# Per-query decay offsets as a third term of the QK matmul, and projection stages moved into the attention loop

**Trace summary.** One profiled execution on the slowest core, in us unless ns is written; L12 is line 12 of the kernel. 1 busy time (PEld: TensorE's weight loads), 2 busy tenths in 40 slices (PEclk: granted clock), 3 DMA queues, 4 the chain that ended last, 5 costly groups with the idle time before them and its releaser, 6 DMA issues.

```text
span 11682.3 us, 105578 instructions; the slowest of 8 cores (11639.7 to 11682.3 us)
## 1 busy us (share of the span) xinstructions
PE 8739.8 (75%) x30800; PEld 3213.9 (28%) x31264; DVE 2982.9 (26%) x6506; ACT 3650.5 (31%) x8129; POOL 125.1 (1%) x157
## 2 busy tenths in 40 slices
PE   6576777768777787787885858677777877878778
PEld 2122332313223132132232313232231322322312
DVE  2313232222322213123123232323222232221221
ACT  1213122241422514415412131413315134153262
POOL 2010000000000000000000000000000000000000
PEclk8586776859567586595595959577685865956856
DMA  9271221304023031040040404031130310301302
GB/s 171 42 160 46 98 68 57 110 5 139 23 67 100 0 123 43 18 136 14 32 130 29 133 13 139 23 104 63 46 120 1 119 47 28 130 9 61 106 1 70
DMA packets 382972, 823.96 MB, mean 71 GB/s; under 512 B 123856, under 2 KB 148560, under 8 KB 382416
## 3 DMA queue, kind: packets, MB, share of 16 engines
q1 hardware_dynamic: 264256, 773.09, 20.2%
q0 software_dynamic: 118160, 44.08, 3.7%
HBM read 783.52 MB, written 77.59 MB: 74 GB/s over the span
## 4 chain that ended last, share of the span: by engine, by line
PE 57%; ACT 15%; DVE 12%; issue 8%; DMA 5%; ACTq 1%; DVEq 0%; SPq 0%; POOL 0%; POOLq 0%
PE pb L202 56%; ACT Pp L222 9%; DVE nrm L235 4%; DVE cvt L235 3%; ACT nrm L222 2%; PE pt L210 1%; DMA xt<-x 1%; DVE hT L235 1%; ACT ytok L222 1%; ACT hb L222 1%; DVE hb L235 1%; DMA ringd<-wd 1%; DMA ring<-wgu 1%; DVE xt L235 1%; DMA ringd<-wscrd 1%
## 5 line engine op out<-in xcount | busy, mean ns | idle before, releaser
L202 PE MATMUL pb<-hT,ring 128*128 128x512 bf16 x13009 | 2987.5, 391 | 124.9 <-DMA ring<-wgu 57.8
L222 ACT ACTIVATE Pp<-pb,Bt 128x256 bf16<-128x256 f32 (+1 forms) x4352 | 1994.0, 465 | 626.3 <-PE pb L202 380.8
L202 PE MATMUL pb<-Pp,Vc 128*65 128x512 bf16 (+3 forms) x2304 | 1334.1, 579 | 1136.1 <-ACT Pp L222 865.6
L202 PEld LDWEIGHTS pb<-hT,ring 128*128 128x128 bf16 x13312 | 1326.7, 100 | 1774.8 <-issue 307.0
L202 PE MATMUL pb<-ringd,scr 128*128 128x512 bf16 x5535 | 1248.7, 384 | 117.4 <-DVE xt L235 56.0
L202 PE MATMUL pb<-scr,KT 64*128 64x512 bf16 (+3 forms) x2304 | 1293.6, 569 | 41.1 <-ACT nrm L222 27.2
L222 ACT ACTIVATE sg<-pb 128x512 f32<-128x512 f32 x704 | 420.3, 597 | 1984.8 <-PE pb L202 1981.9
L235 DVE TENSOR_TENSOR scr<-sg,pb 128x512 bf16<-128x512 f32 x704 | 483.7, 687 | 2137.6 <-PE pb L202 2069.0
L222 ACT ACTIVATE hb<-xt 128x1024 bf16<-128x1024 f32 x256 | 268.7, 1050 | 2360.1 <-DVE xt L235 2165.0
L202 PEld LDWEIGHTS pb<-Pp,Vc 128*65 128x65 bf16 x2304 | 301.8, 131 | 2122.5 <-issue 2118.5
L202 PE MATMUL pb<-ring,scr 64*128 64x512 bf16 (+1 forms) x1504 | 676.9, 627 | 128.1 <-DMA ring<-wscr 73.9
(11 more groups left out here) (96 smaller groups left out, 4167.2 us busy)
## 6 DMA issues: line engine op xcount, KB each, us to landing
ring<-wscr SPq DMA_DIRECT2D x900, 512.0 KB, 3.7
ringd<-wscrd SPq DMA_DIRECT2D x660, 256.0 KB, 2.7
xt<-x SPq DMA_DIRECT2D x64, 512.0 KB, 6.0
out<-ost SPq DMA_DIRECT2D x64, 512.0 KB, 2.7
wscr<-ring SPq DMA_DIRECT2D x60, 512.0 KB, 7.8
ring<-wgu POOLq DMA_DIRECT2D x88, 256.0 KB, 12.1
ring<-wscr SPq DMA_DIRECT2D x60, 256.0 KB, 3.8
ringd<-wd POOLq DMA_DIRECT2D x44, 256.0 KB, 5.5
```

The costliest lines, as they stand in the source:

```text
L202: r = e.matmul(o, l, rh, start=s0, stop=s1)
L222: return P.op("act", lambda e: e.activation(out, in_, func, **kw), reads, writes)
```

**Old kernel.**

- time before, median of 2 runs: 11766.98 us (11668.69 to 11865.26)
- the profiled execution's own time: 11683.91 us
- its span on the slowest core: 11682.3 us
- TensorE matmul, busy: 8739.8 us (75%)
- ScalarE, busy: 3650.5 us (31%)
- VectorE, busy: 2982.9 us (26%)
- exponentials, 128x256, 4096 of them: 1903.1 us, 471 ns each
- QK matmuls, 64x512, 1920 of them in the trace: 1145.0 us, 605 ns each
- PV matmuls, 128x512, 1920 of them: 1180.8 us, 615 ns each
- ScalarE function-table loads, 113: 145.0 us, 1283 ns each

**Computes.**

```python
def forgetting_attention(q, k, v, log_f):
    F = jnp.cumsum(log_f, axis=-1)
    ...
        s = jnp.einsum('bhqd,bhkd->bhqk', q_blk, k, preferred_element_type=jnp.float32) * scale
        s = s + (F_blk[..., :, None] - F[..., None, :])
        s = jnp.where(key_pos[None, :] <= q_pos[:, None], s, -jnp.inf)
        p = jax.nn.softmax(s, axis=-1)
        return jnp.einsum('bhqk,bhkd->bhqd', p.astype(v.dtype), v)
...
    qk_conv = jax.nn.silu(causal_depthwise_conv(jnp.concatenate([mq, mk], axis=-1), conv_w))
    ...
    ml_y = jax.nn.sigmoid(mo.astype(f32)) * merge_heads(head_rms_norm(ml_h, mlstm_out_norm))
```

**Change tried.** The bias is now measured from the end of all 512 queries, so that one exponential serves the block. What each of the four 128-query blocks has over that (times 8, to undo the scale of 0.125) is split into three bf16 pieces, laid out in rows 0, 32 and 64 of `D3`, and added to the logits by a second matmul of 65 rows into the same PSUM group; `sel3` holds ones in those three rows. Apart from that, four of the eight feature-major projection stages (the mLSTM's q and k, with convolution and SiLU) and two of the three token-major ones (the mLSTM's v and its output gate) go to the head of the `side` queue.

```diff
-            for cp in range(8):
+            def fm_stage(cp):
...
+            pre_side = []
+            for cp in range(8):
+                if cp < 4:
+                    fm_stage(cp)
+                else:
+                    pre_side.append(lambda cp=cp: fm_stage(cp))
+            def tm_stage(g):
...
+            tm_stage(0)
+            pre_side.append(lambda: tm_stage(1))
+            pre_side.append(lambda: tm_stage(2))
...
-            for hf in range(2):
-                qi = tile * 4 + 2 * hf + 1
-                dve(lambda e, hf=hf, qi=qi: e.scalar_tensor_tensor(
-                    Bt[:, hf, 0:qi + 1, :], Fcol[:, 0:qi + 1, :], -1.0,
-                    Cend[:, qi + 1:qi + 2, :].to_broadcast([128, qi + 1, 8]), ALU.mult, ALU.add),
-                    ("Fcol", "Cend"), ("Bt",))
+            qe = tile * 4 + 4
+            dve(lambda e: e.scalar_tensor_tensor(Bt[:, 0:qe, :], Fcol[:, 0:qe, :], -1.0,
+                                                 Cend[:, qe:qe + 1, :].to_broadcast([128, qe, 8]), ALU.mult, ALU.add),
+                ("Fcol", "Cend"), ("Bt",))
+            dve(lambda e: e.tensor_tensor(dl32[:, 0, :, :], Cend[:, qe - 3:qe + 1, :],
+                                          Cend[:, qe:qe + 1, :].to_broadcast([128, 4, 8]), ALU.subtract),
+                ("Cend",), ("dl32",))
+            dve(lambda e: e.tensor_scalar(dl32[:, 0, :, :], dl32[:, 0, :, :], 8.0, None, ALU.mult), ("dl32",), ("dl32",))
+            dve(lambda e: e.tensor_copy(dlb[:, 0, :, :], dl32[:, 0, :, :]), ("dl32",), ("dlb",))
...
-            side = deque()
+            side = deque(pre_side)
...
                 Ob = bank()
+                dsl = h % 2
+                for pc in range(3):
+                    dve(lambda e: e.tensor_copy(D3[32 * pc:32 * pc + 1, dsl, :].rearrange("p (i c) -> p i c", i=4),
+                                                dlb[32 * pc:32 * pc + 1, pc, :, h:h + 1].to_broadcast([1, 4, 128])),
+                        ("dlb",), (("D3", dsl),))
...
-                    mm_group([(pb[Sb][:, c0:T], KT[pr, c, kb * 128:(kb + 1) * 128], scr[pr, c, c0:T], True, True)],
-                             (("KT", c, kb // 4), ("scr", c)), (("pb", Sb),))
+                    mm_group([(pb[Sb][:, c0:T], KT[pr, c, kb * 128:(kb + 1) * 128], scr[pr, c, c0:T], True, False),
+                              (pb[Sb][:, c0:T], sel3[0:65, :], D3[0:65, dsl, c0:T], False, True)],
+                             (("KT", c, kb // 4), ("scr", c), ("D3", dsl)) + CONST, (("pb", Sb),))
...
-                    for hf in range(2):
-                        lo = max(c0, hf * 256)
-                        hi = (hf + 1) * 256
-                        if lo >= hi:
-                            continue
-                        act(Pp[:, pi, lo:hi], pb[Sb][:, lo:hi], AF.Exp,
-                            (("pb", Sb), "Bt"), (("Pp", pi),), bias=Bt[:, hf, kb, h:h + 1], scale=0.125)
+                    act(Pp[:, pi, c0:T], pb[Sb][:, c0:T], AF.Exp,
+                        (("pb", Sb), "Bt"), (("Pp", pi),), bias=Bt[:, kb, h:h + 1], scale=0.125)
```

More of the change, by code:

```diff
@@ L100, in build @@
     cf32_d = dram("cf32", [128, 5, 128], F32, "ExternalInput")
-    cbf_d = dram("cbf", [128, 2, 128], BF16, "ExternalInput")
+    cbf_d = dram("cbf", [128, 3, 128], BF16, "ExternalInput")
     NSLAB = 2 * NJ + 8 + 6 + 6
@@ L126, in build @@
     Cend = sb("Cend", [128, NKB + 1, 8], F32)
-    Bt = sb("Bt", [128, 2, NKB, 8], F32)
+    Bt = sb("Bt", [128, NKB, 8], F32)
+    D3 = sb("D3", [65, 2, T], BF16)
+    dl32 = sb("dl32", [128, 2, 4, 8], F32)
+    dlb = sb("dlb", [128, 3, 4, 8], BF16)
     Pp = sb("Pp", [128, 3, T], BF16)
@@ L144, in build @@
     cf32 = sb("cf32_s", [128, 5, 128], F32)
-    cbf = sb("cbf_s", [128, 2, 128], BF16)
+    cbf = sb("cbf_s", [128, 3, 128], BF16)
     ssq = sb("ssq", [128, 8], F32)
@@ L165, in build @@
     mask01 = cbf[:, 1, :]
+    sel3 = cbf[:, 2, :]
     NB = 6
@@ L264, in build @@
     dve(lambda e: e.memset(mV[:], 1.0), (), ("mV",))
+    dve(lambda e: e.memset(D3[:], 0.0), (), (("D3", 0), ("D3", 1)))
     CONST = ("const",)
@@ L378, in build @@
                     rel(B)
-            for g in range(3):
+            pre_side = []
[5 more added lines that the diff above has]
+            def tm_stage(g):
                 slots = []
@@ L427, in build @@
                 rel(B)
-            for hf in range(2):
-                qi = tile * 4 + 2 * hf + 1
-                dve(lambda e, hf=hf, qi=qi: e.scalar_tensor_tensor(
-                    Bt[:, hf, 0:qi + 1, :], Fcol[:, 0:qi + 1, :], -1.0,
-                    Cend[:, qi + 1:qi + 2, :].to_broadcast([128, qi + 1, 8]), ALU.mult, ALU.add),
-                    ("Fcol", "Cend"), ("Bt",))
+            qe = tile * 4 + 4
[7 more added lines that the diff above has]
+            dve(lambda e: e.tensor_copy(dlb[:, 0, :, :], dl32[:, 0, :, :]), ("dl32",), ("dlb",))
+            dve(lambda e: e.tensor_tensor(dl32[:, 1, :, :], dl32[:, 0, :, :], dlb[:, 0, :, :], ALU.subtract), ("dl32", "dlb"), ("dl32b",))
+            dve(lambda e: e.tensor_copy(dlb[:, 1, :, :], dl32[:, 1, :, :]), ("dl32b",), ("dlb",))
+            dve(lambda e: e.tensor_tensor(dl32[:, 1, :, :], dl32[:, 1, :, :], dlb[:, 1, :, :], ALU.subtract), ("dl32b", "dlb"), ("dl32b",))
+            dve(lambda e: e.tensor_copy(dlb[:, 2, :, :], dl32[:, 1, :, :]), ("dl32b",), ("dlb",))
             B = bank()
@@ L731, in make_consts @@
     cf[64, 4, 0:64] = EPS
-    cb = np.zeros((128, 2, 128), ml_dtypes.bfloat16)
+    cb = np.zeros((128, 3, 128), ml_dtypes.bfloat16)
     cb[:, 0, :] = np.eye(128).astype(ml_dtypes.bfloat16)
     cb[:, 1, :] = tri.astype(ml_dtypes.bfloat16)
+    cb[0, 2, :] = 1.0
+    cb[32, 2, :] = 1.0
+    cb[64, 2, :] = 1.0
     return cf, cb
```

**Forecast.** The prediction took TensorE at 1.2 GHz to bound the attention loop; 540 + 50 + 90 + 460 = 1140 us added, about 1000 taken for overlapping waits, giving 12,700 us, range 12,150 to 13,200.

**After the run.** The kernel now needs 8.8% more time.

| | before | after |
|---|---|---|
| median | 11890.28 us (10 runs) | 12902.08 us (11 runs) |
| span of the profiled execution, slowest core | 11682.3 us | 12758.4 us |

The kernel after takes 1.0881 times as long, with an interval of 1.0489 to 1.1274; by the two medians it is 8.5% more. Single times scatter, because in every kernel here some executions run their FFN stretches at a lower granted clock; the factor is taken over those that do not, and the stages are compared on core 0. The projections count from the end of TensorE's instruction before the first projection matmul to the start of the first gate matmul, the gates from there to the first QK, attention from the first QK to the end of the last PV, each summed over the 16 tiles.

What follows compares the result with a forecast made beforehand.

Steps and rivals of the forecast that it cites:

- The limit of the loop: Attention loop: TensorE limits it, ScalarE's busy time hides behind that; a full block goes from 1.215 to about 1.51 us.
- 0.30 us for each of 1792 full blocks, 540 us: Attention loop: the added 512-column matmul, priced at 0.43 us, lengthens 1792 full blocks by 0.30 us each, 540 us.
- the 0.09 us a block: Attention loop: removing one of two exponentials gives TensorE back at most its wait, 0.09 us a block.
- The diagonal, 50 us: Attention loop: the 512 narrower diagonal blocks add some 50 us.
- the copies, 90 us: In front of each head's first QK: three small copies add about 0.7 us x 128 = 90 us.
- The deferral, 70 us a tile against 41 saved: Projection stages moved into attention: about 41 us a tile saved in front, 70 us added in the loop; +460 us.
- The clock: Attention loop: the granted clock decides, and is expected to stay at 0.50, 1.2 GHz.
- The case on the other side: Attention loop: third matmul closes TensorE's gaps, 2.4 GHz granted, block about 0.95 us, kernel near 11,200 us; faster by over 2%: 0.10.

Runs made afterwards that it cites:

- third term alone: The third matmul and the single exponential, with all projection stages back in front of attention; 12571.94 us against 12019.15 us for before beside it.

**Why the prediction was right, and where its sum was off.**

**The outcome.** The kernel was forecast to take 12,700 us, 8% more than before; it took 12902.08 us against 11890.28 us, 8.5% more, inside the stated range of 12,150 to 13,200 us. Both halves of the change cost time. The third matmul is one more 512-column matmul per key block on the engine that limits the attention loop, at 1.2 GHz: taking it out of the kernel after cuts attention from 5882.6 to 5272.3 us, 610 us. The deferred projection stages lengthen attention from 4332.6 to 5497.9 us when they alone are moved, 1165 us, and take only 721 us off the stages in front of it (668.9 and 52.5 us). The halved exponentials, what the change removes, are worth 226 us together with the waits for the new copies: with the deferral and both of these, but no third matmul, attention takes 5272.3 us in place of 5497.9 us.

**The limit of the loop, right.** The prediction said that the exponentials hide behind TensorE and that a full block goes from 1.215 to 1.51 us. On the timeline after, one PV follows the last by 1.51 us; the median step is 1.507 us, and without the third matmul a block takes 1.10 us, so the third matmul adds about 0.41 us where 0.43 us were priced. (The prediction's terms do not quite give its 1.51 us: 1.215 less 0.09 of wait plus 0.43 is 1.555 us.)

**0.30 us for each of 1792 full blocks, 540 us: too much.** With the third term put in alone, the steps of full blocks grew by 292.5 us (3427.6 to 3720.1 us on core 0), 0.163 us each. The block that was read lay at the end of a head of the last tile, where TensorE waits 0.09 us a block; the median step before was 1.351 us, not 1.215 us. Most heads have stretches with mLSTM and normalization steps in ScalarE's queue, and there TensorE stood idle: PV waited 865.6 us in all for exponentials, 0.45 us for each of the 1920 blocks of 512 columns. The page before has that number in the PV group's idle column. With the third term this wait is 415.4 us. Two things share the 450 us, as runs with the projections deferred show: the single exponential, with its copies, cut the wait from 1412.7 to 1173.8 us, and the third matmul then took the place of idle time, from 1173.8 to 921.6 us. So the removed exponential gave back more than the 0.09 us a block at which it was capped (239 us over 1920 blocks are 0.12 us each), and part of the added matmul was free: the 392 full steps near the start of a head, where the head before is normalized, took 1540 us before and 1520 us with the third term alone, and the other 1400 grew by 0.22 us each. What a change in a loop costs is its steady step less what the waits of the other stretches swallow, and one clean block does not show those.

**The diagonal, 50 us, and the copies, 90 us.** The diagonal blocks grew by 24.6 us. The copies cost about twice the forecast: with the third term alone the steps from one head to the next grew by 173.6 us, because the three copies stand in VectorE's queue behind the last diagonal masks of the head before. With the copies issued one head early, the kernel after has that step fall from 3.74 to 2.71 us, and the wait of QK for them from 156.6 to 41.9 us. Another 60 us, in the gates in front of attention (301.6 to 361.4 us), was not in the sum at all: seven small vector steps that split the offsets, and the first head's copies. So the third term comes to 483 us in attention and 60 us in the gates, 543 us, where 680 were forecast.

**The deferral, 70 us a tile against 41 saved, right.** Moved alone, the projection stages added 73 us a tile to attention and saved 45 us in front of it, 444 us in all where 460 were forecast; on top of the third term it cost less, 287 us on this core (284 to 340 us over the eight). The reason holds too. In the loop a convolution stage takes 16.7 us: its two SiLUs wait for VectorE's convolution, bring two function-table loads of 1.28 us, and stand in ScalarE's queue ahead of the next exponential, so that TensorE idles 9.5 us. The Trainium skill ("TensorE: Matmul & The Clock Gate", section "Architectural detail: the array is 16× 32×32, not 1× 128×128") says that ScalarE and VectorE work strictly in order; this trace agrees, with no exponential between 11919.86 and 11931.57 us though the next QK was done by about 11923. With the four convolution stages back in front, and only the token-major stages deferred, the projections, the gates and attention together took 6305.9 us, 277.7 us less than with all deferred. No run kept the stages deferred and moved only their SiLUs, so the shares of the table loads (2.56 us a stage) and of the waits for VectorE (6.76 us) are read from the timeline alone.

**The sum.** Of 1140 us the prediction took 1000, as some waits overlap. The projections, the gates and attention grew by 867.7 us. The 140 us taken off for overlapping waits are 98 us in attention, where the two halves, each put in alone, add 1647.9 us and both together 1550.0 us. The profiled execution after is 998.5 us longer on that core, and that this is so near 1000 us is partly luck: the third term was priced 137 us too high, and 126.3 us lie in the FFN stretches, at a lower granted clock that no run here ties to the change.

**The clock, right in the main.** The case on the other side was a loop granted 2.4 GHz, with 0.95 us a block and a kernel near 11,200 us. The third matmul did close TensorE's gaps, busy 23.00 of 23.00 us in one stretch, and the granted clock stayed at 0.50, 1.2 GHz. The Trainium skill ("TensorE: Matmul & The Clock Gate", section "Part 1: The HAM clock gate") says that "the default state is throttled, and activity releases the throttle"; this stretch does not agree, as TensorE had no idle time in it and was not released. By that sentence alone the case on the other side would have been the likely one. Where the loop was granted 2.4 GHz, in a run with the third matmul over 128 rows, a block took 0.97 us, so that case had its price right. One thing was put wrongly: the deferred matmuls were taken to run at 1.2 GHz, but among them 628 us of attention were granted more than 0.50, none of which the kernel before has.

**What to carry to other kernels.**

Before trading work on one engine for work on another, ask which of them the steady step is limited by, and at which granted clock: here, at 1.2 GHz, a 512-column matmul cost the loop 0.41 us of TensorE, about as much as the exponential that it saved took on ScalarE (0.47 us), and TensorE was the limit. To price a change in a loop, take the steady step from the timeline and the total wait from the idle column, since the waits of the uneven stretches swallow part of any added work. Work moved into a loop to fill waits must not pass through the queue of an engine on which the loop itself waits: here a chain that goes to VectorE and back held ScalarE's queue for 11.7 us, 6.8 us of it waiting.

**What the runs showed that was not expected.**

Filling the third matmul's operands out to 128 rows changed the granted clock, though the added rows hold zeros. With 65 rows, in after, nothing behind the first 100 us of any tile's attention was granted more than 0.50, on core 0, with TensorE never idle for long stretches. With 128 rows and the same columns, 32 stretches behind those first 100 us were granted more, together with the others 989 us of attention in place of 628 us, and 89.5 us were won; each of the eight cores had 937 to 1086 us above 0.50, against 597 to 635 us. What sets a stretch off, and why it ends, no run here shows.
